# Memory attention of the samples on quarters of the array, with output products between its steps; band output products in the last pairs of heads

## The edit

Band: the output products of token tiles 0 and 1 (`oS` and `oA`, 0 to 3) stand in the last four pairs of heads (m = 12 to 15), two in each; the sum of squares is split so that tiles 0 and 1 are ready at m = 11. The output products 4 to 7 stand one in each step of the band attention of the samples, where there were two.

Memory: each head of a sample pair has a quarter of the array (32 columns, two samples x 16 queries). Scores take 16 matmuls of 256 columns on 32-column tiles (before 16 of 256 on 64-column tiles), the products with the values 16 of 256 on 32-column tiles (before 8 of 512 on 64), the transposes 2 (before 8). ScalarE writes the turned probabilities in four copies with zeros between (before one copy). The output products `mo` with `x2T` and `rt` stand in the seven steps, one `mo` in each; the rest follows behind them. The first expert weights still wait for the last `smT`.

```diff
--- before.py
+++ after.py
-OUT_FILL = [[]] + [[("oS", i), ("oA", i)] for i in range(8)] + [[("oS", 8)], []]
+PAIR_OUT = {m: [("oS", m - 12), ("oA", m - 12)] for m in range(12, 16)}
+
+SCALED = {"oS": (2, 3, 5, 6, 7), "oA": (1, 4, 8, 9, 10)}
+
+OUT_FILL = [[]] + [[(kind, i)] for i in range(4, 8) for kind in ("oS", "oA")] + [[("oS", 8)], []]
+MEM_OUT = [[("mo", 0)], [("mo", 1)], [("mo", 2), ("x2T", 0), ("x2T", 1)], [("rt", 0), ("mo", 3)], [("mo", 4), ("x2T", 2), ("x2T", 3)],
+           [("rt", 1), ("mo", 5)], [("mo", 6), ("x2T", 4), ("x2T", 5)], [("rt", 2), ("mo", 7)], [("mo", 8), ("x2T", 6), ("x2T", 7)],
+           [("rt", 3), ("mo", 9)], [("x2T", 8), ("x2T", 9)], [("rt", 4)]]
...
+        if m == 11:
+            o.append(("ss", 0))
+        o += PAIR_OUT.get(m, [])
...
+    o.append(("ss", 1))
...
+        o += MEM_OUT[i]
         if 0 <= i - 2 < 4:
-            o += [("smPV", 2 * (i - 2)), ("smPV", 2 * (i - 2) + 1)]
+            o.append(("smPV", i - 2))
         if 0 <= i - 3 < 4:
-            o += [("smT", 2 * (i - 3)), ("smT", 2 * (i - 3) + 1)]
-    for t in range(NT + 1):
-        if t < NT:
-            o.append(("mo", 2 * t))
-        if t >= 1:
-            o += [("x2T", 2 * t - 2), ("x2T", 2 * t - 1)]
-        if t >= 1:
-            o.append(("rt", t - 1))
-        if t < NT:
-            o.append(("mo", 2 * t + 1))
+            o.append(("smT", i - 3))
+    for units in MEM_OUT[7:]:
+        o += units
     o += [("rank", 0), ("tab", 0)]
     return o
...
-        qblk2 = at(R, NB, 8, 64)
+        qblk2 = at(R, NB // 2, 2, 8, 32)
+        sm_pt = [[at(R + 2048 + 512 * j + 256 * b2, 2, P) for b2 in range(2)] for j in range(2)]
...
-            done(sp, ("smT", NB - 1))
+            done(sp, ("smT", NB // 2 - 1))
...
-                    pe.wait_ge(S["branch_scaled"], 2 * NT if (kind, i // 2) == ("oA", NT - 1) else 2 * NT - 1)
+                    pe.wait_ge(S["branch_scaled"], SCALED[kind][i // 2])
...
+                if m == 11:
+                    pe.wait_ge(S["sq_ready"], 4)
+                    square_sums(0, [(br, j) for br in range(2) for j in range(2)])
+                out_products(PAIR_OUT.get(m, []))
...
-            square_sums(0, [(0, j) for j in range(NT)] + [(1, j) for j in range(NT - 1)])
+            square_sums(1, [(0, j) for j in range(2, NT)] + [(1, j) for j in range(2, NT - 1)])
...
-            pe.wait_ge(S["qblk2_ready"], 1)
-            for i in range(7):
-                if i < 4:
-                    ps = claim(pe, ("mS", n + i))
-                    for b2 in range(2):
-                        b = 2 * i + b2
-                        pe.wait_ge(S[f"kc{b % 4}"], 16 * mem_loads(b))
-                    for k in range(8):
-                        for b2 in range(2):
-                            b = 2 * i + b2
-                            last = nc.tensor.matmul(ps[64 * b2:64 * b2 + 64, 0:NM], qblk2[:, b, k, :], mkc[b % 4][:, k, :],
-                                                    start=(k == 0), stop=(k == 7))
-                    last.then_inc(product_ready, 1)
-                if 0 <= i - 1 < 4:
-                    mem_turn(n + i - 1)
-                if 0 <= i - 2 < 4:
-                    pe.wait_ge(drained["mPT"], n + i - 1)
-                    for c in range(2):
-
-                        ps = claim(pe, ("smPV", 2 * (i - 2) + c))
-                        for b2 in range(2):
-                            b = 2 * (i - 2) + b2
-                            pe.wait_ge(S[f"vc{b % 4}"], 16 * mem_loads(b))
-                        for k in range(2):
-                            for b2 in range(2):
-                                b = 2 * (i - 2) + b2
-                                last = nc.tensor.matmul(ps[64 * b2:64 * b2 + 64, :], mPT[(n + i - 2) % 4][:, k, 64 * b2:64 * b2 + 64],
-                                                        mvc[b % 4][:, k, 512 * c:512 * c + 512], start=(k == 0), stop=(k == 1))
-                        last.then_inc(product_ready, 1)
-                if 0 <= i - 3 < 4:
-                    for c in range(2):
-                        j = 2 * (i - 3) + c
-                        ps = claim(pe, ("smT", j)).rearrange("p (a b) -> p a b", a=4)
-                        pe.wait_ge(drained["smPV"], j + 1)
-                        for a in range(4):
-                            last = nc.tensor.transpose(ps[:, a, :], sm_rows[(i - 3) % 2][:, (4 * c + a) * P:(4 * c + a + 1) * P], ident)
-                        last.then_inc(product_ready, 1)
-
-            wo2 = [w_at(13), w_at(14)]
-            pe.wait_ge(drained["mPV"], n)
-            pe.wait_ge(drained["smT"], NB)
...
             def mem_out_rows(i, within=None):
 
                 ps = claim(pe, ("mo", i))
+                wo2 = w_at(13 + i % 2, i < 2)
+                pe.wait_ge(*((drained["mPV"], 4 * (i // 2) + 4) if i < 8 else (drained["smT"], NB // 2)))
                 for k in range(KT):
                     if k == 3 and within is not None:
                         router(within)
-                    last = nc.tensor.matmul(ps, oT[:, k, tok(i // 2)], wo2[i % 2][:, k, :], start=(k == 0), stop=(k == KT - 1))
+                    last = nc.tensor.matmul(ps, oT[:, k, tok(i // 2)], wo2[:, k, :], start=(k == 0), stop=(k == KT - 1))
                 last.then_inc(product_ready, 1)
 
-            for t in range(NT + 1):
-                if t < NT:
-                    mem_out_rows(2 * t)
-                if t >= 1:
-                    for hh in range(2):
-                        pe.wait_ge(drained["mo"], 2 * t - 1 + hh)
-                        turn_rows("x2T", 2 * t - 2 + hh)
-                if t < NT:
-                    mem_out_rows(2 * t + 1, t - 1 if t else None)
-            router(NT - 1)
+            def mem_rows_turn(i):
+                pe.wait_ge(drained["mo"], i + 1)
+                turn_rows("x2T", i)
+
+            def mem_out(step):
+
+                for kind, i in MEM_OUT[step]:
+                    if kind == "mo":
+                        mem_out_rows(i, i // 2 - 1 if i % 2 and i > 1 else None)
+                    if kind == "x2T":
+                        mem_rows_turn(i)
+                if step == 11:
+                    router(NT - 1)
+
+            pe.wait_ge(S["qblk2_ready"], 1)
+            for i in range(7):
+                if i < 4:
+                    ps = claim(pe, ("mS", n + i))
+                    for b2 in range(2):
+                        b = 2 * i + b2
+                        pe.wait_ge(S[f"kc{b % 4}"], 16 * mem_loads(b))
+                    for k in range(2):
+                        for b2 in range(2):
+                            for h in range(MH):
+                                last = nc.tensor.matmul(ps[32 * h:32 * h + 32, 0:NM], qblk2[:, i, b2, 2 * h + k, :],
+                                                        mkc[(2 * i + b2) % 4][:, 2 * h + k, :], start=(k == b2 == 0), stop=(k == b2 == 1))
+                    last.then_inc(product_ready, 1)
+                mem_out(i)
+                if 0 <= i - 1 < 4:
+                    mem_turn(n + i - 1)
+                if 0 <= i - 2 < 4:
+                    pe.wait_ge(drained["mPT"], n + i - 1)
+                    ps = claim(pe, ("smPV", i - 2))
+                    for b2 in range(2):
+                        b = 2 * (i - 2) + b2
+                        pe.wait_ge(S[f"vc{b % 4}"], 16 * mem_loads(b))
+                    for k in range(2):
+                        for b2 in range(2):
+                            for h in range(MH):
+                                last = nc.tensor.matmul(ps[32 * h:32 * h + 32, 0:MD], sm_pt[i % 2][b2][:, k, 32 * h:32 * h + 32],
+                                                        mvc[(2 * i - 4 + b2) % 4][:, k, MD * h:MD * h + MD],
+                                                        start=(k == b2 == 0), stop=(k == b2 == 1))
+                    last.then_inc(product_ready, 1)
+                if 0 <= i - 3 < 4:
+                    ps = claim(pe, ("smT", i - 3)).rearrange("p (a b) -> p a b", a=4)
+                    pe.wait_ge(drained["smPV"], i - 2)
+                    for a in range(2):
+                        last = nc.tensor.transpose(ps[:, a, :], sm_rows[(i - 3) % 2][:, a * P:(a + 1) * P], ident)
+                    last.then_inc(product_ready, 1)
+
+            mem_out(7)
+            mem_out(8)
+            mem_out(9)
+            mem_out(10)
+            mem_out(11)
...
+            def sample_mem_pt(j):
+
+                n = len(MEM_UNITS)
+                done(act, ("mPT", n + j))
+                if j >= 2:
+                    done(act, ("smPV", j - 2))
+                src = bank(("mPT", n + j)).rearrange("p (a h b s) -> p a h b s", a=4, h=MH, b=2)[:, 0:2]
+                for b2 in range(2):
+                    dst = sm_pt[j % 2][b2].rearrange("p a (h b s) -> p a h b s", h=MH, b=2)
+                    for k in range(2):
+                        ins = A(dst[:, k, :, b2, :], src[:, k, :, b2, :], ACT.Copy)
```

(230 more changed lines are left out.)

1 line of the change is left out of this document (removed).

## The computation

```python
# 1. mixer: SSM group and band attention (8 heads x 64), output product
cat = concatenate([rms_norm(y_s, out_norm_ssm), rms_norm(y_att, out_norm_att)], axis=-1)
x = x + einsum('btc,cd->btd', cat, w_out)
# 2. memory attention: 4 heads x 256, 256 memory tokens per stream
h = rms_norm(x, norm_mem)
q = rms_norm(einsum('btd,de->bte', h, w_mem_q).reshape(bsz, t, 4, 256), mem_q_gain)
s = einsum('bqhd,bkhd->bhqk', q, mem_k) * 256 ** -0.5
p = softmax(s, axis=-1)
o = einsum('bhqk,bkhd->bqhd', p, mem_v).reshape(bsz, t, 1024)
x = x + einsum('btd,de->bte', o, w_mem_o)
# 3. MoE: top 1 of 4 groups, then top 2 of 8 SwiGLU experts in it (32 experts, 1024 -> 256 -> 1024)
x = x + hier_moe(rms_norm(x, norm_ffn), ...)
```

## Baseline

| what | us |
|---|---|
| time, median of 3 (lowest to highest) | 1023.47 (1022.66 to 1024.13) |
| profiled execution, its own time | 1020.06 |
| profiled execution, its span | 1018.2 |

### Profiler output for the unedited kernel

How to read it: one execution, slowest core, us unless ns; L and a number is a source line. 1 busy time by engine, 2 the same in 40 slices (tenths; PEclk the granted TensorE clock), 3 DMA queues, 4 the chain that set the end, 5 groups by cost and what they waited for, 6 DMA issues and landing times.

```text
span 1018.2 us, 13170 instructions
## 1 busy us (share of the span) xinstructions
PE 891.7 (88%) x4892; PEld 517.6 (51%) x4892; DVE 394.6 (39%) x1057; ACT 207.6 (20%) x490; POOL 152.8 (15%) x217
## 2 busy tenths in 40 slices
PE   5999989797899899999998978999899999891950
PEld 2444455453546644454546944455866656560520
DVE  1733474836445843433434411334552111110105
ACT  1411141221434613310212412011011111110110
POOL 0223300000024700400111200010111111110000
PEclk9999989899999979999998989999899999996985
DMA  9652322355530624522513156810669999998767
GB/s 353 259 104 58 98 90 83 105 194 157 172 156 1 270 103 175 221 101 93 216 64 124 42 220 234 372 42 21 239 248 426 425 425 423 424 421 372 300 262 310
DMA packets 42847, 213.94 MB, mean 210 GB/s; under 512 B 7057, under 2 KB 13721, under 8 KB 30289
## 3 DMA queue, kind: packets, MB, share of 16 engines
q1 hardware_dynamic: 33648, 188.56, 47.3%
q0 software_dynamic: 8416, 21.92, 6.7%
q10 hardware_dynamic: 720, 2.62, 0.6%
HBM read 195.36 MB, written 22.96 MB: 214 GB/s over the span
## 4 chain that ended last, share of the span: by engine, by line
PE 71%; DMA 14%; DVE 8%; SPq 3%; ACT 2%; issue 2%; POOLq 0%; POOL 0%; DVEq 0%; ACTq 0%
PE banks L797 29%; PE banks L527 9%; PE banks L1214 7%; DMA arena<-in_exp_gu 6%; PE banks L539 4%; DMA arena<-in_exp_dn 3%; PE banks L827 3%; SPq L693 2%; DVE arena L1761 2%; DMA arena<-moe_scratch 2%; PE banks L1153 1%; PE banks L546 1%; DMA arena<-in_x_t 1%; PE banks L1167 1%; PE banks L914 1%
## 5 line engine op out<-in xcount | busy, mean ns | idle before, releaser
L797 PE MATMUL banks<-arena 128*128 128x512 f32 (+1 forms) x816 | 351.7, 583 | 6.5 <-DVE arena L2172 3.0
L797 PEld LDWEIGHTS banks<-arena 128*128 128x128 f32 x816 | 152.5, 193 | 171.9 <-issue 166.5
L527 PE MATMUL banks<-arena 128*64 128x256 f32 (+2 forms) x1024 | 126.1, 399 | 31.2 <-DMA arena<-in_exp_gu 31.2
L527 PEld LDWEIGHTS banks<-arena 128*64 128x64 f32 (+2 forms) x1024 | 88.8, 146 | 73.7 <-issue 46.0
L1761 DVE TENSOR_TENSOR arena<-arena 128x16 f32<-128x16 f32 (+13 forms) x219 | 83.4, 381 | 84.9 <-ACT arena L1483 31.8
L1214 PE MATMUL banks<-arena 128*128 128x512 f32 x160 | 70.6, 595 | 0.6 <-DVE arena L2202 0.6
L539 PE MATMUL banks<-arena 128*64 128x512 f32 (+2 forms) x256 | 62.4, 599 | 8.3 <-ACT arena L1569 7.6
L2462 DVE SCALAR_TENSOR_TENSOR arena<-arena,banks 128x256 f32<-128x256 f32 x17 | 7.2, 421 | 147.0 <-ACT arena L1564 147.0
L1605 POOL TENSOR_SCALAR arena<-arena 128x2 f32<-128x2 f32 (+5 forms) x32 | 7.2, 224 | 359.8 <-ACT arena L1549 122.3
L1723 POOL DMA_INDIRECT moe_scratch<-arena,out_idx x17 | 17.3, 1016 | 207.8 <-ACT arena L1574 207.8
L1214 PEld LDWEIGHTS banks<-arena 128*128 128x128 f32 x160 | 29.7, 190 | 34.8 <-issue 34.8
(11 more groups left out here) (297 smaller groups left out, 1014.3 us busy)
## 6 DMA issues: line engine op xcount, KB each, us to landing
arena<-in_exp_gu SPq DMA_DIRECT2D x32, 2048.0 KB, 20.7
arena<-in_exp_dn SPq DMA_DIRECT2D x32, 1024.0 KB, 23.5
arena<-in_dense_w SPq DMA_DIRECT2D x14, 2048.0 KB, 9.7
arena<-in_ck_t SPq DMA_DIRECT2D x8, 1024.0 KB, 7.5
arena<-in_cv SPq DMA_DIRECT2D x8, 1024.0 KB, 5.5
arena<-in_cmk_t SPq DMA_DIRECT2D x8, 1024.0 KB, 8.1
arena<-in_cmv SPq DMA_DIRECT2D x8, 1024.0 KB, 5.5
arena<-in_x_rows SPq DMA_DIRECT2D x2, 2560.0 KB, 14.1
```

The lines of the kernel that those rows point to most:

```text
L527: last = nc.tensor.matmul(banks[r0:r0 + n, 2 + half, 0:FF], x[:, k, r0:r0 + n], w[:, k, half * FF:(half + 1) * FF], start=(k == 0), stop=( ...
L797: last = nc.tensor.matmul(ps[:, 0:n], lhs(i), rhs(i), start=(i == 0), stop=(i == k - 1))
```

## Forecast, written ahead of the run

TensorE was taken to set the pace in both places, by its work and idle time. From 1023.5 us, 24.5 (memory) and 1 (band) come off, giving 998 us, 8 times in 10 between 991 and 1008 us.

## On the chip

New time over old: 0.9705, so faster.

| kernel | median us | lowest to highest | runs |
|---|---|---|---|
| before | 1023.07 | 1020.57 to 1024.13 | 4 |
| changed | 991.49 | 990.03 to 993.0 | 4 |

The ratio is 0.9705 (95% interval 0.9686 to 0.9725), which of 1023 us is 30 us less (28 to 32).

A forecast was written before the change was run, and what follows sets the result against it.

The forecast's parts named there:

- cover the softmax too: Memory attention: 81.06 us of output products set between the steps cover waits for keys (one of 5.91 us) and for the softmax.
- On quarters the scores take about 1.8 us, all four steps 18 us of work.: Samples' memory attention: a step's scores fall from 3.62 to about 1.8 us, TensorE work of four steps to 18 us.
- About 99 us, with 2 us for new short waits 101.: Memory attention with output products: 125.6 us become about 99, about 101 with 2 us of waits, 24 to 25 less.
- The band part gives about 1 us: some 3 us of gains against 1 to 3 us of key waits.: Band stage: wait and sums of squares shorten by perhaps 3 us, late keys may cost 1 to 3, about 1 less.
- a wait of 2.54 us ahead of the sums of squares: Band stage: this wait and the 4.00 us of sums of squares shorten a little, perhaps 3 us in all.
- The case of the other side: Samples' band steps stay at 11 us, keys queued behind values; 28 us paid twice, about 1027 us; chance of slower 0.03.
- The gain carries through to the end.: Expert stage, bound by its DMA stream, starts when its first block does; 11 MB of weights have some 50 us before.

## Looking back

### Why the prediction was right, and where its sizes were off

**The main cause.** The memory attention of the samples and its output products, from the first scores to the last product, went from 125.6 us (44.5 with 35.5 us of TensorE work, then 81.1) to 98.7 us, all but 0.4 us of it work at full clock. That is 26.9 of the 28.5 us between the two profiled executions. The memory part of the change does two things: each head gets a quarter of the array (32 columns) in place of half the array for all heads of a sample, and the output products stand between the steps. The gain needs both. With the quarters alone, products behind the steps, the stretch was 118.1 us; with the products between the steps but the array in halves it was 115.0; with neither (the band part of the change alone) 123.8. So alone they bring 5.7 and 8.7 us, together 25.1 (differences are taken before rounding).

**Why they need each other.** Shorter steps alone meet their loads: with the quarters and no cover, TensorE waited 13.1 us for keys and values and ran at a mean granted clock of 0.77, and 18 us of work took 37.3 us. In the longest of these waits, 6.6 us, the DMA engines were 0.99 busy, so the loads were under way all that time, and their rate held the step. Leaving out the loads of samples 4 to 7 brought these steps to 18.7 us (halves: 34.5), and the whole stretch to 99.7 us (115.6) with the products still behind. The steps then had 0.9 us as their longest wait for the softmax. So the output products serve as cover for the loads. The prediction had them cover the softmax too; that is at most about 1 us here.

**"On quarters the scores take about 1.8 us, all four steps 18 us of work."** Right: 1.93 us by the trace in place of 3.62, and 17.4 us of work for the four steps in the run without the later loads. The estimate came from four 32-column matmuls of 512 columns in the band stage that took 1.06 us together. The Trainium skill, page TensorEngine Tiling (Array Packing), section Overview, gives up to 4x for a small dimension of 32 or less and up to 2x for 64 or less; the trace agrees, since going from halves to quarters nearly halves the time of the scores (3.62 to 1.93 us). In the whole stretch the quarters save 16.4 us (115.04 against 98.66).

**"About 99 us, with 2 us for new short waits 101."** 98.7 us. The allowance was the mis-sized term: one wait of 0.4 us was left. With 7 us of products in each step, no load and no softmax came late.

**"The band part gives about 1 us: some 3 us of gains against 1 to 3 us of key waits."** Half right, and too small: 3.4 us by the trace, 3.5 us (0.7 to 6) by the time of the kernel with the band part alone. The gains were to come from a wait of 2.54 us ahead of the sums of squares and from the 4.00 us of these sums. The wait stayed, at 2.55 us. What went instead is a wait of 2.7 us for ScalarE in the last pairs of heads, which the moved output products cover; the prediction didn't name it. The sums did shrink, from 3.9 to 2.2 us at half clock, with the rest, 0.95 us, now among the pairs at full clock. The waits for keys came as feared, 2.8 us in the sample steps: their old pace of 11 us hid a load that takes 7.3 us to land, and their new pace of 7.5 us doesn't quite. But the steps' waits for VectorE, 2.7 us before, went at the same time, so their idle time grew by only 0.6 us. So 4.0 us of gains stood against 0.6 us of cost: the gains had a source the sum left out, and the cost was offset by a wait that went. The case of the other side, that the steps keep their old 11 us, didn't come.

**"The gain carries through to the end."** Nearly. The prediction gave the 11 MB of first expert weights some 50 us ahead of the experts. They were issued from 654.6 us on, 54.5 us ahead of the first expert, which didn't wait for them. It began 30.5 us earlier (709.2 against 739.7 us), and from there to the end it took 280.5 us instead of 278.5. That these 2 us come from the change isn't shown: the kernel with the band part alone, whose memory attention is the old one, took 280.8 us for the same part, and the four other kernels, all with the band part, 279.5 to 280.5; whether the band part has a share in it stays open. 1.5 of the 2 us lie in one place, the products behind a wait of 25 us for weights, which took 9.9 us instead of 8.4. The kernel before, unchanged, ranged from 1014 to 1024 us over 13 runs, so 2 us can't be told from its scatter.

**The sum.** Forecast: 24.5 + 1 = 25.5 us less, 998 us. Measured: 26.9 + 3.4 + 0.2 for the routing - 2.0 = 28.5 us in the profiled executions. The medians, 1023.07 and 991.49, lie 31.6 us apart, since the profiled execution of the kernel before was the fastest of its four; the ratio of 0.9705 makes it 30 us with an interval of 28 to 32. The 991.5 us lie at the low edge of the range (991 to 1008): two small terms were guessed low, the waits in the memory part and the band, by 2.4 us each.

### What to carry to other kernels

When a stage's matmuls are made shorter, ask in the same breath what its loads do. A stage that works 36 of 43 us and loses six to loads has little to gain from less work: halving its work brought 5.7 us, and 16.4 us once other ready work stood between its steps. Independent products that ran full already (81 us at 80.6 busy) are good cover, since here they cost nothing to move; give each step enough of them that a load issued at one step has landed by the next but one, and take them from a stage that has room, since the band's sample steps, which lost half of their output products, began to wait for keys. And look at what a moved product takes the place of: in the band's last pairs it covered a wait that nobody had counted, and left the one that was meant.

### What the runs showed of the hardware

- Switching between 32-column tiles and the full array at every step had no cost that the trace shows: in 64.13 us in which the two alternate TensorE was busy for all 64.13. Scores between two full-array products took 1.93 us; two sets back to back, with the products behind the steps, took 3.66. The ends of matmuls are modelled in the profile, so a cost of some 0.1 us each way would not be seen.
- A long wait can cost twice. Behind an idle time of 6.59 us the same 16 matmuls took 3.64 us instead of 1.90, at a granted clock of 0.50 instead of 1.00. Their ratio is near that of the two levels, 1.2 and 2.4 GHz. The Trainium skill, page TensorE: Matmul & The Clock Gate, section Part 1: The HAM clock gate, says that idle time brings the array down to 1.2 GHz; the run agrees. Not every wait did it: in the kernel before, the products behind a wait of 2.46 us took 3.65 us at a clock of 1.00, as long as those without one.
- The same four 1 MB loads of keys landed 9.6 us (median) after their issue where short steps issued them within 2.6 us, and 6.9 us where they were spread over 9.7 us. Issued within 4.3 us they took 8.9 us in the kernel before and 7.1 us in the one with the band part alone, so the rate at which they are issued isn't all of it. With the same code of the sample steps, these two kernels waited 8.4 and 5.8 us for keys and values.
